# Moving the experts' value sum and the residual of an eight-core kernel's last stage from VectorE to TensorE

## The chip, the cores and the metric

The kernel is one program on all 8 NeuronCores of one Trainium2 chip, two dies of four cores (0 to 3, 4 to 7). The metric is device time of one execution in microseconds, that of the slowest core. The cores exchange nothing: each computes the first block for all 256 tokens and the last stage for 32 tokens of its own, which it writes to its own part of the output.

## What is computed

A first transformer block (gated linear attention, a convolutional feed-forward layer, sparse attention, a second feed-forward layer, a final norm) is followed by a second block (an mLSTM and a forgetting attention side by side) and by a product-key layer of single-neuron experts. Only this last layer concerns the change:

```python
def block(xb):                               # xb: normed tokens
    ...
    ids = jnp.take_along_axis(cand_id, pos, axis=-1).reshape(tb, PEER_HEADS * PEER_TOPK)
    gate = jax.nn.softmax(top_s, axis=-1).reshape(tb, PEER_HEADS * PEER_TOPK)
    u = u_emb[ids]
    act = jax.nn.gelu(jnp.einsum('ted,td->te', u, xb), approximate=False)
    w = (gate * act).astype(xb.dtype)
    return jnp.einsum('te,ted->td', w, v_emb[ids])
...
h_res = h_res + _peer(_rmsnorm(h_res, norm_ffn[layer]), ...)
```

There are 8 heads with 16 experts each, so 128 experts a token; both tables have 16384 rows of 1024 fp32 numbers (4 KB).

## The kernel before, in words

The program is written by hand: each engine has its own list of instructions (`block.tensor`, `block.vector`, `block.scalar`, `block.gpsimd`, `block.sync`), and semaphores order them. Up to some 895 us the weights are streamed from HBM through a ring of seven 512 KB slots, and TensorE (PE) multiplies. Then the last stage begins.

**Layout of the last stage.** A core's 32 tokens (`OWN`) stand four times (`HPC`) in the 128 partitions: partition 32*b + t belongs to token t and to two of the eight heads. So a partition needs 32 experts (2 * `PK`), and one *row* below is the gather of one expert for each of the 128 partitions: 128 table rows of 4 KB, 512 KB in all, fetched by an indirect DMA that GpSimd (POOL) issues (L1690). There are 32 rows of `peer_u` (n = 0 to 31) and then 32 rows of `peer_v` (n = 32 to 63; value row e is n = 32 + e). They go through a ring of 20 slots (`GRING`): POOL issues row n once VectorE (DVE) has counted `used` up to n - 19, that is, once row n - 20 was read. Each slot has a semaphore `rows_in` that rises when its row is complete.

**Keys.** For each of the 32 rows of `peer_u` DVE multiplies the row by the token's features and sums (L2265), one `SCALAR_TENSOR_TENSOR` of 128x1024 a row; ScalarE (ACT) takes the gelu of the first 16 sums once they are there, and of the last 16 at the end (L1634).

**Values.** DVE then multiplies gelu and gate into `wexp` (L2269, two pieces of 16) and adds up the value rows: row e is scaled by `wexp[:, e]` and added to one of two accumulators, `x[:, e % 2, :]` (L2276 for the first two, L2279 for the other 30).

**Fold, residual, output.** When all 64 rows are read, PE sums both accumulators over the four strips of partitions by a 128x32 matrix of ones and zeros (`con("fold")`): eight matmuls 128x32 by 128x256 that write quarter s of the features to partitions 32*s to 32*s + 31 of PSUM bank 3 (L1316). DVE adds the residual `x_own` to each quarter (L2282, four instructions of 32x256), and the SyncE queue (SP) writes the output in two transfers of 32x512, each after two of the four additions (L738). PE has no other work from the spread of the tokens over the partitions (L1309) to the fold.

`strip(bank, s, 256)` is the 32-partition strip s of a PSUM bank, `quarter(s)` the columns 256*s to 256*s + 255. `keep_busy(bank, count)` issues `count` matmuls of the 128x128 identity by 128x256 constants into a bank that nobody reads (L421); the kernel uses it in earlier stages where PE would stand still.

An fp32 matmul shows as two MATMUL records and two LDWEIGHTS records in the trace.

Of the kernel before, what the change touches and what calls it, by code (L numbers as in the profile page):

```python
# [22 lines left out]
ALU = mybir.AluOpType  # L23
# [175 lines left out]
def build(nc, stream, params, consts, own, keys, g_final, g_ffn2, peer_u, peer_v, x_in, meta_in, out):  # L199
# [5 lines left out]
    with ctx:  # L205
# [98 lines left out]
        (x_own, _, xsn, xgain, x_rep), _ = carve(NKEY * SEQ - 5 * D, D, D, D, D, D)  # L304
        gathered = arena[:, 0:GRING * D].rearrange("p (s n) -> p s n", n=D)
# [396 lines left out]
        def strip(bank, s, width):  # L702
            return ps[s * OWN:(s + 1) * OWN, bank, 0:width]
# [12 lines left out]
        def _(sp):  # L716
# [19 lines left out]
            for half in range(2):  # L736
                sp.wait_ge(fin_ok, 2 * half + 2)
                sp.dma_start(out[:, half * 512:(half + 1) * 512], x_rep[0:OWN, half * 512:(half + 1) * 512]).then_inc(out_sem, 16)  # L738
            sp.wait_ge(out_sem, 32)
# [3 lines left out]
        def _(pe):  # L743
# [568 lines left out]
            pe.wait_ge(used, 4 * PK)  # L1312
            pe.wait_ge(rep_ok, 1)
            for a in range(2):
                for s in range(HPC):
                    last = nc.tensor.matmul(strip(3, s, QUARTER), con("fold"), x[:, a, quarter(s)], start=(a == 0), stop=(a == 1),  # L1316
                                            tile_position=(0, s * OWN))
            last.then_inc(fold_done, 1)
# [319 lines left out]
        def _(pool):  # L1638
# [45 lines left out]
            for n in range(4 * PK):  # L1684
                if n in READY:
                    pool.wait_ge(ids_ok, READY.index(n) + 1)
                if n >= GRING:
                    pool.wait_ge(used, n - GRING + 1)
# [6 lines left out]
        def _(dve):  # L1695
# [564 lines left out]
            dve.wait_ge(rep_ok, 1)  # L2260
            for e in range(2 * PK):
                dve.wait_ge(rows_in[e % GRING], 16 * (e // GRING + 1))
# [4 lines left out]
            for part in range(2):  # L2267
                dve.wait_ge(gelu_ok, part + 1)
                dlink(dve, nc.vector.tensor_tensor(wexp[:, part * PK:(part + 1) * PK], gel[:, part * PK:(part + 1) * PK],  # L2269
                                                   tops[:, part * PK:(part + 1) * PK], ALU.mult))  # L2270
            for e in range(2 * PK):
                n = 2 * PK + e
                acc = x[:, e % 2, :]
                dve.wait_ge(rows_in[n % GRING], 16 * (n // GRING + 1))
                if e < 2:
                    nc.vector.tensor_scalar(acc, gathered[:, n % GRING, :], wexp[:, e:e + 1], None, ALU.mult).then_inc(used, 1)  # L2276
                else:
                    dve.wait_ge(used, n - 1)
# [140 lines left out]
```

## Time and profile before

| | us |
|---|---|
| median of 3 runs (lowest, highest) | 1020.95 (1020.32, 1021.82) |
| the profiled execution | 1022.05 |
| its span on core 1, the slowest | 1020.2 |
| spans of the 8 cores | 1010.3 to 1020.2 |
| busy on core 1: PE, DVE, ACT, POOL | 848.0, 688.0, 466.5, 112.2 |

The profile is of the profiled execution, whose time is 1.85 us longer than its span. Each core's times count from its own first instruction. DMA moved 173.22 MB on core 1; 39.33 MB of it went through the queue of POOL. Rows of the trace are shown below, ahead of the prediction.

### The profile page before, as it was taken

The numbers are of one execution on the slowest core, as the hardware profiler recorded it, in microseconds if no ns is written. First come the engines' busy times: TensorE is split into PE (matmuls) and PEld (weight loads), VectorE is DVE, ScalarE is ACT, GpSimd is POOL, SyncE is SP. The second block draws the span as 40 slices with busy tenths as digits, with TensorE's granted clock in tenths as the row PEclk, the third lists the DMA queues.
The fourth block names the chain that finished last, engine by engine and source line by source line (L and its number), as shares of the span: only waits on it lengthen the run. The fifth ranks groups of instructions, "written<-read, shape, count | busy, mean of one in ns | idle before, by whom it ended". The sixth has DMA issues, their size and how long they took to land.

```text
span 1020.2 us, 14070 instructions; the slowest of 8 cores (1010.3 to 1020.2 us)
## 1 busy us (share of the span) xinstructions
PE 848.0 (83%) x5544; PEld 704.4 (69%) x5544; DVE 688.0 (67%) x1191; ACT 466.5 (46%) x820; POOL 112.2 (11%) x119
## 2 busy tenths in 40 slices
PE   5999999999999989889999999999999996610000
PEld 5877578999999889657668899999978763200000
DVE  4585457777777888765335777777778554187588
ACT  4464355555555657775545655555564534010000
POOL 1000000000000027200000000000000001047770
PEclk9999999999999999999899999999999996665555
DMA  9455034666666536272005665666653439549994
GB/s 281 121 184 171 15 106 133 181 187 186 188 186 186 177 86 185 82 207 62 1 1 174 194 188 185 186 190 182 187 195 109 126 100 317 211 144 339 334 336 170
DMA packets 48194, 173.22 MB, mean 170 GB/s; under 512 B 5520, under 2 KB 6672, under 8 KB 47744
## 3 DMA queue, kind: packets, MB, share of 16 engines
q1 hardware_dynamic: 36528, 129.85, 42.2%
q0 software_dynamic: 10800, 39.33, 11.5%
q10 hardware_dynamic: 800, 3.14, 1.0%
q8 instruction: 44, 0.72, 0.3%
q14 instruction: 22, 0.18, 0.1%
HBM read 171.12 MB, written 0.13 MB: 168 GB/s over the span
## 4 chain that ended last, share of the span: by engine, by line
PE 65%; DVE 17%; issue 7%; ACT 6%; DMA 3%; another core or an unknown queue 1%; SPq 0%; ACTq 0%; DVEq 0%
PE ps L605 11%; PE ps L592 10%; PE ps L593 10%; PE ps L594 10%; PE ps L629 9%; DVE ring_lo L572 3%; DMA ring<-stream 3%; DVE xn L2265 2%; DVE x L2279 2%; PE ps L1058 1%; PE ps L1287 1%; PE ps L922 1%; PE ps L1032 1%; PE ps L858 1%
## 5 line engine op out<-in xcount | busy, mean ns | idle before, releaser
L592 PE MATMUL ps<-ffn_x_hi,ffn_hi 128*128 128x256 f32 x704 | 198.4, 282 | 2.3 <-DVE ffn_x_lo L471 2.3
L593 PE MATMUL ps<-ffn_x_lo,ffn_hi 128*128 128x256 f32 x704 | 198.5, 282 | 0.0
L594 PE MATMUL ps<-ffn_x_hi,ring_lo 128*128 128x256 f32 x704 | 198.3, 282 | 0.0
L572 DVE TENSOR_TENSOR ring_lo<-ring,ffn_hi 128x1024 fp32r<-128x1024 f32 x132 | 157.5, 1221 | 0.0
L565 ACT ACTIVATE ffn_hi<-ring 128x1024 fp32r<-128x1024 f32 x132 | 138.6, 1053 | 38.8 <-PE ps L605 38.8
L592 PEld LDWEIGHTS ps<-ffn_x_hi,ffn_hi 128*128 128x128 f32 x704 | 133.2, 189 | 4.8 <-issue 3.0
L593 PEld LDWEIGHTS ps<-ffn_x_lo,ffn_hi 128*128 128x128 f32 x704 | 132.7, 188 | 1.8
L594 PEld LDWEIGHTS ps<-ffn_x_hi,ring_lo 128*128 128x128 f32 x704 | 133.1, 189 | 0.0
L1342 ACT ACTIVATE arena<-ps,prm 128x256 f32<-128x256 f32 x88 | 49.7, 565 | 137.0 <-PE ps L594 136.8
L572 DVE TENSOR_TENSOR ring_lo<-ring,early_hi 128x1024 fp32r<-128x1024 f32 x53 | 69.1, 1310 | 45.3 <-ACT early_hi L565 45.0
L1316 PE MATMUL ps<-x,cst 128*32 128x256 f32 x16 | 1.9, 634 | 115.8 <-DVE x L2279 115.8
L1706 DVE SCALAR_TENSOR_TENSOR arena<-ps,prm,arena 128x255 f32<-128x255 f32 x88 | 42.5, 482 | 65.9 <-ACT arena L1342 65.7
L565 ACT ACTIVATE early_hi<-ring 128x1024 fp32r<-128x1024 f32 x53 | 55.9, 1064 | 59.0 <-PE ps L629 32.0
L1316 PEld LDWEIGHTS ps<-x,cst 128*32 128x32 f32 x16 | 0.6, 158 | 117.1 <-DVE x L2279 116.6
L605 PE MATMUL ps<-ffn_hi,hT_hi 128*128 128x512 f32 x176 | 55.3, 395 | 0.7 <-DVE hT_lo L615 0.5
L605 PE MATMUL ps<-ffn_hi,hT_lo 128*128 128x512 f32 x176 | 55.1, 394 | 0.0
L605 PE MATMUL ps<-ring_lo,hT_hi 128*128 128x512 f32 x176 | 54.9, 392 | 0.0
L2265 DVE SCALAR_TENSOR_TENSOR xn<-arena 128x1024 f32<-128x1024 f32 x32 | 38.7, 1252 | 16.9 <-remote 13.4
L1681 POOL DMA_DIRECT2D arena<-stream x8 | 4.4, 560 | 413.5 <-DVE x L536 320.5
L1709 DVE SCALAR_TENSOR_TENSOR arena<-ps,prm,arena 128x254 f32<-128x254 f32 x88 | 42.4, 482 | 3.1
L1646 POOL TENSOR_TENSOR xn<-nsa_x_hi,nsa_x_lo 128x2048 f32<-128x2048 f32 x1 | 4.6, 4603 | 344.8 <-DVE nsa_x_lo L471 344.8
L1690 POOL DMA_INDIRECT arena<-peer_u,ids x32 | 33.1, 1034 | 54.3 <-DVE ids L2228 45.9
(539 smaller groups left out, 1925.2 us busy)
## 6 DMA issues: line engine op xcount, KB each, us to landing
ring<-stream SPq DMA_DIRECT2D x241, 512.0 KB, 4.2
arena<-stream POOLq DMA_DIRECT2D x8, 512.0 KB, 7.7
prm<-params SPq DMA_DIRECT2D x1, 1124.0 KB, 12.6
cst<-consts SPq DMA_DIRECT2D x1, 1033.0 KB, 15.8
x<-x_in ACTq DMA_DIRECT2D x2, 512.0 KB, 5.3
arena<-keys ACTq DMA_DIRECT2D x1, 1024.0 KB, 8.6
early<-stream POOLq DMA_DIRECT2D x2, 512.0 KB, 16.6
arena<-arena SPq DMA_DIRECT2D x4, 128.0 KB, 4.1
```

The source lines that it names most:

```text
L565: nc.scalar.activation(W_HI[name][tile % HI], ring[:, n % RING, :], ACT.Copy).then_inc(hi_ok, 1)
L572: nc.vector.tensor_tensor(ring_lo[:, n % RING, :], ring[:, n % RING, :], W_HI[name][tile % HI].bitcast(F32), ALU.subtract).then_inc(lo_ok, 1)
L592: nc.tensor.matmul(ps[:, bank, 0:width], w_hi[:, c, :], x_hi[:, c, :], start=(c == 0), stop=False)
L593: nc.tensor.matmul(ps[:, bank, 0:width], w_hi[:, c, :], x_lo[:, c, :], start=False, stop=False)
L594: last = nc.tensor.matmul(ps[:, bank, 0:width], w_lo[:, c, :], x_hi[:, c, :], start=False, stop=(c == KC - 1))
L605: last = nc.tensor.matmul(ps[:, ROWB[t][half], :], a, w[:, half * 512:(half + 1) * 512], start=st, stop=sp_)
L629: last = nc.tensor.matmul(ps[0:a.shape[1], pair[half], :], a, w[:, half * 512:(half + 1) * 512], start=(k == 0 and i == 0), stop=(k == KC ...
L1342: nc.scalar.activation(dst, ps[:, s, 0:SEQ], ACT.Identity, bias=cw[:, f, s, 3:4], scale=cw[:, f, s, 2:3]).then_inc(c0_done, 1)
L1690: pool.indirect_dma_start(gathered[:, n % GRING, :], None, peer_u if n < 2 * PK else peer_v, bass.IndirectOffsetOnAxis(ap=ids[:, e:e + 1], ...
L1706: nc.vector.scalar_tensor_tensor(dst[:, 1:SEQ], ps[:, s, 0:SEQ - 1], cw[:, f, s, 1:2], dst[:, 1:SEQ], ALU.mult, ALU.add).then_inc(dve_step, 1)
L1709: nc.vector.scalar_tensor_tensor(dst[:, 2:SEQ], ps[:, s, 0:SEQ - 2], cw[:, f, s, 0:1], dst[:, 2:SEQ], ALU.mult, ALU.add).then_inc((cg_done ...
L2265: nc.vector.scalar_tensor_tensor(product[:, (e % 2) * D:(e % 2 + 1) * D], gathered[:, e % GRING, :], 1.0, x_rep, ALU.mult, ALU.mult, accum ...
```

## The change

The value rows are summed by PE instead of DVE, in PSUM bank 3, where the residual is put first.

- DVE builds the weights for PE: `foldw[p, e, t]` = `fold[p, t] * wexp[p, e]`, 16 experts at a time in one `TENSOR_TENSOR` of 128x512 (`fold_weights`), the first half ahead of key row 19, the second after key row 31. They lie in `x[:, 0, :]`, where one accumulator was. The 32 instructions of L2276 and L2279 go.
- PE first puts the residual into the bank (four matmuls with the 32x32 identity), and then for each value row, when it is complete, multiplies: four matmuls 128x32 by 128x256, one for each quarter, all 32 rows into the same sum. For rows 16 to 30 two `keep_busy` matmuls stand ahead of these four. The fold of eight matmuls goes.
- POOL's last 12 issues (n = 52 to 63) wait for PE (`pq_done`) instead of DVE (`used`) to have read the slot.
- At the end DVE copies the 128x256 sum out of PSUM in one instruction, and SP issues four transfers of 32x256 instead of two of 32x512.

```diff
+        foldw = x[:, 0, :]
...
-            for half in range(2):
-                sp.wait_ge(fin_ok, 2 * half + 2)
-                sp.dma_start(out[:, half * 512:(half + 1) * 512], x_rep[0:OWN, half * 512:(half + 1) * 512]).then_inc(out_sem, 16)
-            sp.wait_ge(out_sem, 32)
+            sp.wait_ge(fin_ok, 1)
+            for s in range(HPC):
+                sp.dma_start(out[:, quarter(s)], x_rep[s * OWN:(s + 1) * OWN, 0:QUARTER]).then_inc(out_sem, 16)
+            sp.wait_ge(out_sem, 16 * HPC)
...
-            pe.wait_ge(used, 4 * PK)
             pe.wait_ge(rep_ok, 1)
-            for a in range(2):
+            foldwv = v3(foldw, OWN)
+            for s in range(HPC):
+                last = nc.tensor.matmul(strip(3, s, QUARTER), ident[0:OWN, 0:OWN], x_own[0:OWN, quarter(s)], start=True, stop=False,
+                                        tile_position=(0, s * OWN))
+            last.then_inc(own_done, 1)
+            pe.wait_ge(own_done, 3)
+            for e in range(2 * PK):
+                n = 2 * PK + e
+                if e % PK == 0:
+                    pe.wait_ge(xsn_ok, 3 + e // PK)
+                pe.wait_ge(rows_in[n % GRING], 16 * (n // GRING + 1))
+                if PK <= e < 2 * PK - 1:
+                    keep_busy(5, 2)
                 for s in range(HPC):
-                    last = nc.tensor.matmul(strip(3, s, QUARTER), con("fold"), x[:, a, quarter(s)], start=(a == 0), stop=(a == 1),
-                                            tile_position=(0, s * OWN))
-            last.then_inc(fold_done, 1)
+                    last = nc.tensor.matmul(strip(3, s, QUARTER), foldwv[:, e, :], gathered[:, n % GRING, quarter(s)],
+                                            start=False, stop=(e == 2 * PK - 1), tile_position=(0, s * OWN))
+                last.then_inc(pq_done if e < 2 * PK - 1 else fold_done, 1)
...
-                if n >= GRING:
+                if n >= GRING + 2 * PK:
+                    pool.wait_ge(pq_done, n - GRING - 2 * PK + 2)
+                elif n >= GRING:
                     pool.wait_ge(used, n - GRING + 1)
...
+            def fold_weights(part):
+
+                dve.wait_ge(gelu_ok, part + 1)
+                dlink(dve, nc.vector.tensor_tensor(wexp[:, part * PK:(part + 1) * PK], gel[:, part * PK:(part + 1) * PK],
+                                                   tops[:, part * PK:(part + 1) * PK], ALU.mult))
+                nc.vector.tensor_tensor(v3(foldw, OWN)[:, part * PK:(part + 1) * PK, :], bcast(con("fold").unsqueeze(1), PK, OWN),
+                                        bcast(wexp[:, part * PK:(part + 1) * PK].unsqueeze(2), PK, OWN), ALU.mult).then_inc(xsn_ok, 1)
+
             for e in range(2 * PK):
+                if e == PK + 3:
+                    fold_weights(0)
                 dve.wait_ge(rows_in[e % GRING], 16 * (e // GRING + 1))
...
-            for e in range(2 * PK):
-                n = 2 * PK + e
-                acc = x[:, e % 2, :]
-                dve.wait_ge(rows_in[n % GRING], 16 * (n // GRING + 1))
-                if e < 2:
-                    nc.vector.tensor_scalar(acc, gathered[:, n % GRING, :], wexp[:, e:e + 1], None, ALU.mult).then_inc(used, 1)
-                else:
-                    dve.wait_ge(used, n - 1)
-                    nc.vector.scalar_tensor_tensor(acc, gathered[:, n % GRING, :], wexp[:, e:e + 1], acc, ALU.mult, ALU.add).then_inc(used, 1)
+            fold_weights(1)
             dve.wait_ge(fold_done, 1)
-            for s in range(HPC):
-                nc.vector.tensor_tensor(x_rep[0:OWN, quarter(s)], strip(3, s, QUARTER), x_own[0:OWN, quarter(s)], ALU.add).then_inc(fin_ok, 1)
+            nc.vector.tensor_copy(x_rep[:, 0:QUARTER], ps[:, 3, 0:QUARTER]).then_inc(fin_ok, 1)
```

The order of PE's instructions at the end of the program, before (names are tensors, `rows_in3` the semaphore of slot 3; in brackets what an instruction waits for):

```order
L1309 MATMUL ps<-arena,cst 128x512 [waits xsn_ok]
L1309 MATMUL ps<-arena,cst 128x512
L1316 MATMUL ps<-x,cst 32x256 [waits rep_ok,used]
L1316 MATMUL ps<-x,cst 32x256 x7
L205 UNCONDITIONAL_BRANCH
```

The last rows of the same place in the changed kernel, value rows 28 to 31 (L422 is `keep_busy` there, L1328 the value sum):

```order
L422 MATMUL ps<-cst 128x256 [waits rows_in0]
L422 MATMUL ps<-cst 128x256
L1328 MATMUL ps<-arena,x 32x256 x4
L422 MATMUL ps<-cst 128x256 [waits rows_in1]
L422 MATMUL ps<-cst 128x256
L1328 MATMUL ps<-arena,x 32x256 x4
L422 MATMUL ps<-cst 128x256 [waits rows_in2]
L422 MATMUL ps<-cst 128x256
L1328 MATMUL ps<-arena,x 32x256 x4
L1328 MATMUL ps<-arena,x 32x256 [waits rows_in3]
L1328 MATMUL ps<-arena,x 32x256 x3
L205 UNCONDITIONAL_BRANCH
```

PE had one wait for all rows, and eight matmuls; now it waits for every row, and from row 16 to row 30 the fillers stand behind that wait and ahead of the row's own four matmuls.

DVE's last instructions in the changed kernel, from key row 30 on (L2290 is the key sum there, L2279 and L2281 the weights, L2294 the copy):

```order
L2290 SCALAR_TENSOR_TENSOR xn,arena<-arena 128x1024 [waits used,rows_in10]
L2290 SCALAR_TENSOR_TENSOR xn,arena<-arena 128x1024 [waits used,rows_in11]
L2279 TENSOR_TENSOR arena<-arena 128x16 [waits gelu_ok]
L2281 TENSOR_TENSOR x<-cst,arena 128x512 [waits dve_step]
L2294 COPY arena<-ps 128x256 [waits fold_done]
L205 UNCONDITIONAL_BRANCH
```

After the second half of the weights DVE now has nothing but the copy; the 32 instructions that read the value rows are gone from it.

## Rows read from the trace of the kernel before

**Rows 1.** Spans and mean granted clock of the two slowest cores.

```profile
core 1: 1020.2 us, clock 0.911
core 2: 1019.2 us, clock 0.912
```

**Rows 2.** Core 1, chain that ended last: start us, us, engine, tile, line.

```profile
1013.03 1.29 DVE x L2279
1014.37 1.98 PE ps L1316 x16
...
1017.71 0.43 DVE arena L2282
```

**Rows 3.** Core 1, groups by line, 890 to 1021: busy us, mean ns | idle before.

```profile
L2265 DVE SCALAR_TENSOR_TENSOR xn<-arena 128x1024 f32<-128x1024 f32 x32 | 38.7, 1252 | 16.9 <-remote 13.4 <-DVE xn L2265 1.7 <-issue 1.7
...
L2279 DVE SCALAR_TENSOR_TENSOR x<-arena,x 128x1024 f32<-128x1024 f32 x30 | 36.9, 1282 | 2.6 <-DVE x L2279 1.8 <-issue 0.7
...
L2190 DVE COPY arena<-ps 128x256 f32<-128x256 f32 x2 | 0.8, 420 | 8.6 <-PE ps L1287 8.6
```

**Rows 4.** Core 1, timeline: start us, us, engine, line, operation [idle before <-releaser].

```profile
912.89 0.69 DVE L2224 TENSOR_TENSOR arena<-arena,cst 128x512 f32<-128x512 f32 x1
...
926.03 0.94 POOL L1690 DMA_INDIRECT arena<-peer_u,ids  x1 [0.27 <-issue]
...
991.16 1.19 POOL L1690 DMA_INDIRECT arena<-peer_v,ids  x1 [0.27 <-issue]
...
993.89 20.42 DVE L2279 SCALAR_TENSOR_TENSOR x<-arena,x 128x1024 f32<-128x1024 f32 x17 [0.17 <-DVE x L2279]
1014.37 1.93 PE L1316 MATMUL ps<-x,cst 128*32 128x256 f32 x16 [115.77 <-DVE x L2279]
```

**Rows 5.** Core 2, timeline of DVE.

```profile
992.11 1.28 DVE L2279 SCALAR_TENSOR_TENSOR x<-arena,x 128x1024 f32<-128x1024 f32 x1 [0.25 <-DMA arena<-peer_v,ids]
994.65 18.72 DVE L2279 SCALAR_TENSOR_TENSOR x<-arena,x 128x1024 f32<-128x1024 f32 x15 [1.26 <-DMA arena<-peer_v,ids]
```

**Rows 6.** DMA in 40 slices: core 1, 1008 to 1012; core 2, 1001 to 1013.

```profile
GB/s 82 41 123 0 82 82 0 82 41 41 82 41 41 82 0 41 41 0 41 41 0 41 0 41 41 0 41 41 0 41 41 0 41 0 0 0 0 0 0 0
...
GB/s 410 396 423 437 382 437 437 423 410 437 423 437 410 410 382 396 328 259 300 287 246 178 109 96 109 109 55 27 27 27 27 27 27 27 27 14 0 27 0 0
```

**Rows 7.** Core 1, windows: length, busy PE, PEld, DVE, ACT, POOL; PEclk, DMA share, GB/s.

```profile
862.00:870.00 8.00, 6.21 (x94) 3.15 (x98) 2.26 (x10) 2.42 (x6) 0.00 (x0) 0.50 0.99 345
...
872.00:873.00 1.00, 1.00 (x20) 0.53 (x16) 0.00 (x0) 0.00 (x0) 0.00 (x0) 0.73 1.04 328
...
889.00:890.00 1.00, 1.00 (x12) 0.23 (x8) 0.00 (x0) 0.00 (x0) 0.00 (x0) 0.69 0.00 0
...
974.00:991.00 17.00, 0.00 (x0) 0.00 (x0) 15.52 (x14) 0.00 (x0) 13.66 (x13) 0.50 1.00 336
992.00:1003.00 11.00, 0.00 (x0) 0.00 (x0) 10.39 (x9) 0.00 (x0) 0.35 (x1) 0.50 0.97 346
1003.00:1014.00 11.00, 0.00 (x0) 0.00 (x0) 11.00 (x10) 0.00 (x0) 0.00 (x0) 0.50 0.30 123
```

**Rows 8.** Core 1, timeline of PE: dense stretches, and fillers at the upper clock.

```profile
754.95 6.74 PE L421 MATMUL ps<-cst 128*128 128x256 f32 x30
...
868.21 5.34 PE L1265 MATMUL ps<-ring,arena 128*32 128x256 f32 x56 [0.38 <-DVE arena L2168]
...
884.33 4.48 PE L1287 MATMUL ps<-ring,arena 128*32 128x512 f32 x18 [0.52 <-DVE arena L2183]
```

**Rows 9.** Core 1, timeline of PE: neighbours that use different parts of the array.

```profile
475.00 0.38 PE L1036 MATMUL ps<-shiftT,pick_r 48*128 48x256 f32 x1
475.32 0.39 PE L1038 MATMUL ps<-q_two,k_hi 128*128 128x256 f32 x1
475.54 0.28 PE L1038 MATMUL ps<-q_two,k_lo 128*128 128x256 f32 x1
...
852.46 1.08 PE L1202 MATMUL ps<-ring,xo 128*32 128x128 f32 x16 [0.77 <-DMA ring<-stream]
853.48 0.80 PE L1208 MATMUL ps<-arena,cst 128*128 128x128 f32 x2
```

**Rows 10.** Core 1, the output transfers: durations of the issues, and issue to landing.

```profile
L738 SPq DMA_DIRECT2D out<-arena x2: 340/350/361, 1017.3 to 1018.2; - x2
...
DMA to landing us min/median/max: 1.6/1.7/1.7
```

More of the change, by code:

```diff
@@ L2266, in _ @@
                                                accum_out=dots[:, e:e + 1]).then_inc(used, 1)
[L2267 to L2270, printed above, removed]
-            for e in range(2 * PK):
-                n = 2 * PK + e
-                acc = x[:, e % 2, :]
-                dve.wait_ge(rows_in[n % GRING], 16 * (n // GRING + 1))
-                if e < 2:
-                    nc.vector.tensor_scalar(acc, gathered[:, n % GRING, :], wexp[:, e:e + 1], None, ALU.mult).then_inc(used, 1)
-                else:
-                    dve.wait_ge(used, n - 1)
-                    nc.vector.scalar_tensor_tensor(acc, gathered[:, n % GRING, :], wexp[:, e:e + 1], acc, ALU.mult, ALU.add).then_inc(used, 1)
+            fold_weights(1)
             dve.wait_ge(fold_done, 1)
-            for s in range(HPC):
-                nc.vector.tensor_tensor(x_rep[0:OWN, quarter(s)], strip(3, s, QUARTER), x_own[0:OWN, quarter(s)], ALU.add).then_inc(fin_ok, 1)
+            nc.vector.tensor_copy(x_rep[:, 0:QUARTER], ps[:, 3, 0:QUARTER]).then_inc(fin_ok, 1)
 def column_tiles(w, dst):
```

## Prediction

> **What bounds the kernel now.** The cores come first, since the time is that of the slowest: core 1 with 1020.2 us and core 2 with 1019.2 [rows 1]. The chain of core 1 shows what stands at the end: the last value sum on DVE, PE's fold, DVE's four additions, and the output [rows 2]. Up to there DVE is never idle for long: in the 11 us from 1003 it is busy for all 11, while the DMA engines work for 0.30 of that time [rows 7]. So on core 1 the last stretch is DVE's, 17 value sums in 20.42 us, 1.20 each, ending at 1014.31 [rows 4]. The DMA view says how far ahead of it the data is: on core 1 the last packet of a gather lies in slice 33 of 40, before 1011.3 [rows 6].
>
> Core 2 differs. Its last 15 sums take 18.72 us from 994.65, 1.25 each, so the last one starts at 1012.09 [rows 5]; the last gather packet lies in slice 36, before 1011.8 (the later one belongs to no gather: the queue view counts one instruction fetch there) [rows 6]. DVE starts the last row 0.3 to 0.6 us after its last packet, so here the landing sets the end. With about 0.4 us from packet to start, core 1's last row is there at 1011.7, 1.3 us before DVE takes it up [rows 2].
>
> From 974 to 1003 the DMA engines are at 1.00 and 0.97 of their time with 336 and 346 GB/s [rows 7]. A faster reader of the rows does not make them land sooner; it can win only what lies behind the landing. PE's clock is at 0.50, its lower level of 1.2 GHz, in all these windows, where PE does nothing [rows 7].
>
> **The end of the program.** Before, on core 1, 1014.31 to the end of the span are 5.9 us: fold 1.98 with its hand-over, additions to 1018.14 (the last starts at 1017.71, 0.43 long) [rows 2], then 2.06 for the last transfer (issue 0.34, landing 1.7 from the issue [rows 10], end of program). On core 2 the 1.28 us of the last sum come on top, so its landing is followed by 1019.2 - 1012.09 = 7.1 us. After the change, once PE has finished: one hand-over of 0.07 as after the fold, one copy of 128x256 from PSUM at 0.42 [rows 3], and four issues in place of one: the last leaves three issues of 0.35 later [rows 10], 3 * 0.35 + 2.06 = 3.11. Together 3.60. Two transfers more could also cost nothing beyond the first (2.06) or a whole landing each; I take the issues.
>
> **PE's work for a row.** One strip group of four matmuls: the 16 records of the fold, two groups, last 1.93 us at 1.2 GHz [rows 4], of which about 0.2 is the end of the last matmul, so 0.85 a group, and half of that, 0.43, at 2.4 GHz. Rows 0 to 15 cost only this, less than the 1.25 to 1.5 us between rows, and nothing at the end. DVE's first `fold_weights`, about 1.1 us with its 128x512 operation at 0.69 [rows 4], falls where DVE's key sums wait 16.9 us in total [rows 3], and the second is ready 20 us ahead of row 16: both cost nothing. The residual matmuls run in the long stretch in which PE is idle: nothing. POOL's last 12 issues now wait for PE's rows 0 to 11, which have no fillers and are read as they land; nothing stands behind them in POOL's queue, nor behind PE's waits for rows in PE's.
>
> Rows 16 to 30 also carry two fillers. At the upper level 30 records, 15 fillers, take 6.74 us [rows 8]: 0.45 each, 0.90 a row. And PE changes from the whole array to strips and back in each of these rows. A change costs something: records that follow each other in the same shape start 0.22 us apart (475.32, 475.54), where the shape changes 0.32 apart (475.00, 475.32) [rows 9], so 0.10 a change, 0.20 a row. (At the lower level the same shows: the 128*128 record starts 0.06 us before the strips' last one ends [rows 9].) Sum: 0.90 + 0.43 + 0.20 = **1.53 us a row** at 2.4 GHz, some 2.8 at 1.2. No row shows fillers and strips in alternation; the bounds are 1.33, if the changes hide behind the filler, and 1.65, if nothing of neighbouring records overlaps.
>
> The Trainium skill (TensorEngine Tiling (Array Packing), Key Properties) says that a change of tiling mode drains TensorE. Taken at its word a record would start only where the one before ends: 0.38 apart instead of 0.32 by the records above, 30 changes, 1.8 us more in all. The trace still shows an overlap of 0.06 across a change, so the row decides.
>
> **The clock.** When row 16 comes, PE has been working about 0.85 of every 1.25 to 1.5 us. A stretch like that, 6.21 of 8 us busy, stayed at 0.50 [rows 7]. In two dense stretches the clock rose after they began: begun at 868.21 [rows 8], it rose within the window 872 to 873 (mean 0.73); begun at 884.33, within 889 to 890 (0.69) [rows 7]. A mean of 0.73 puts the step at 872.54 and one of 0.69 at 889.62: 4.3 and 5.3 us after the start. I take 4.8, in which PE does 1.7 rows instead of 3.1 and falls 2.2 us behind; bounds 0 (already up) and 3.
>
> **Sum.** On core 2 row 16 starts at 992.11, when it lands [rows 5]. PE: 992.11 + 15 * 1.53 + 2.2 + last row 0.6 (0.43 and its end) = 1017.9, against 1012.7 had it kept up with the landing. With 3.60 the core ends at 1021.5, before 1019.2: 2.3 later. On core 1 row 16 is not seen to land; DVE takes it at 995.09 (993.89 and 1.20), and with core 2's pace back from 1011.7, 15 rows at 1.25, it lands at 993.0. PE ends at 993.0 + 22.95 + 2.2 + 0.6 = 1018.75, the core at 1022.3, 2.1 later; 4.2 later if row 16 lands only at 995.09. So the slowest core goes from 1020.2 to 1022.3, and the profiled execution from 1022.05 to 1024.15. The three runs' median is 1.1 below that execution; 1020.95 + 2.1 = **1023.0 us**. The term that decides is not an engine's busy time: DVE handed a row over every 1.20 to 1.25 us, PE needs 1.53.
>
> **Rivals.**
> - *The clock is up when row 16 comes, or its row costs 1.35* (no change). Then 2.2 or 15 * 0.18 = 2.7 us fall away: 1020.3 to 1020.8. For it: bursts of rows ahead of row 16 make PE dense earlier. Against: the 8 us above.
> - *PE keeps up* (faster). If row 16 lands 5 us earlier on the slow cores, as it may on core 1 where landings are hidden behind DVE, or both relief terms above come together, PE ends with the last landing: core 2 at 1012.09 + 0.6 + 3.6 = 1016.3, 3.9 below 1020.2, less some lag: **1017.4**. It decides at 1012.1 - 15 * 1.53 - 2.2 = 986.9 for the landing of row 16, or at a row price under 1.25 with the clock up. Against it: row 16 on core 2 landed at 992.11 and the next 15 within 20 us.
> - *POOL, no longer beside DVE, lets rows land sooner*. POOL's issue takes 0.94 us at its quickest and 1.19 at its last [rows 4]; 12 issues, 3 us sooner, 1020.0. Against: DMA share of 1.00 while POOL issues and 0.97 for 11 us after [rows 7]; the queue is never empty. The Trainium skill (SBUF — State Buffer, Who interferes with whom) says that a DVE instruction with two SBUF inputs contends with a GpSimd one that reads SBUF. Those key and value sums have two such inputs, and the longer issues agree with it; the DMA share says that it costs no landing.
> - *The clock does not rise at all* (far slower): 15 * 2.8 + 1.1 + 3.6 after 993.0 is 1039.7, so 1040. Both dense stretches in the rows rose.
> - *The change is not what it says*: the sum would leave DVE, but the end would not. That is the forecast itself; the wait moves from DVE's sums to PE's queue.
>
> **Chances.** 0.2% is 2.0 us, about what a measurement here can tell from no change. Forecast 0.46 (row 16 and clock within their bounds give 1021.5 to 1026: 0.35 slower, 0.11 no change), rival one 0.26 (0.21 no change, 0.03 faster, 0.02 slower), rival two 0.20 (faster), POOL 0.05 (half faster, half no change), clock 0.03 (slower). Faster 0.25, same 0.35, slower 0.40. The range takes in rival two at 1017.4 and row 16 at 995.09 with 1.65 a row: 1020.95 + 4.2 + 1.8 = 1027, cut to 1026, leaving the clock case out. The likeliest case alone: 1021.5 to 1026.
>
> **What would show it.** Right: on the slow cores PE in one dense run from row 16 to the end, 1.5 us a row, clock 0.50 for its first 4 to 5 us and then 1.00, the last matmul 3 to 7 us after the last gather packet, then about 3.6 us to the end. DVE would be idle through the value rows, and the DMA share as before. Wrong: PE idle between rows in the last 10 us, and its last matmul within 1.5 us of the last packet; then the end is the landing plus 4.2. A row price of 1.35 or 1.65 would show in the pitch of the fillers; a clock of 0.50 to the end would show in the windows.

## The result, and the profile after

The changed kernel took 1030.08 us (median of 7 runs, 1027.2 to 1034.18) against 1021.82 for the kernel before on the same chip (1019.89 to 1026.69): a ratio of 1.0073 as estimated from all runs, with a 95% interval of 1.005 to 1.0096. In a second set it was 1.0049 (1.0029 to 1.007). Runs in which one half of the cores showed a lower granted clock and a longer span are left out throughout. By these ratios it is slower by 5 to 7.5 us; the forecast was 1023.0, a ratio of 1.0020, and 1030.08 lies above its range.

The profiled execution took 1030.54 us. Its two slowest cores, one in each half of the chip (they answer to [rows 1]):

```profile
core 0: 1028.7 us, clock 0.920
...
core 4: 1027.1 us, clock 0.920
```

The timeline of core 0 from value row 16 on (start us, us, engine, line, operation; L422 is the fillers, L1328 a row's four strip products):

```profile
997.66 2.04 PE L422 MATMUL ps<-cst 128*128 128x256 f32 x4 [0.26 <-DMA arena<-peer_v,ids]
999.64 1.08 PE L1328 MATMUL ps<-arena,x 128*32 128x256 f32 x8
1000.65 2.08 PE L422 MATMUL ps<-cst 128*128 128x256 f32 x4
1002.66 0.64 PE L1328 MATMUL ps<-arena,x 128*32 128x256 f32 x8
...
1006.49 1.13 PE L422 MATMUL ps<-cst 128*128 128x256 f32 x4
1007.55 0.64 PE L1328 MATMUL ps<-arena,x 128*32 128x256 f32 x8
1008.12 1.13 PE L422 MATMUL ps<-cst 128*128 128x256 f32 x4
...
1023.85 1.07 PE L1328 MATMUL ps<-arena,x 128*32 128x256 f32 x16
1024.99 0.42 DVE L2294 COPY arena<-ps 128x256 f32<-128x256 f32 x1 [55.59 <-PE ps L1328]
1025.44 1.75 SPq L739 DMA_DIRECT2D out<-arena  x4
```

After 997.66 no row has a wait: PE is dense to its end at 1024.92. From filler to filler is 1.63 us (1006.49 to 1008.12), at the upper clock. Before, DVE took a row every 1.20 to 1.25 us here [rows 4, 5]. Windows of the same core (length, busy time and records of PE, PEld, DVE, ACT, POOL; PEclk, DMA share, GB/s):

```profile
974.00:991.00 17.00, 8.92 (x68) 1.60 (x64) 0.00 (x0) 0.00 (x0) 12.74 (x14) 0.50 1.00 330
997.00:1001.00 4.00, 3.74 (x17) 1.72 (x14) 0.00 (x0) 0.00 (x0) 0.00 (x0) 0.50 1.02 415
1001.00:1004.00 3.00, 3.00 (x16) 1.66 (x15) 0.00 (x0) 0.00 (x0) 0.00 (x0) 0.73 0.81 332
1004.00:1015.00 11.00, 11.00 (x84) 5.51 (x83) 0.00 (x0) 0.00 (x0) 0.00 (x0) 1.00 0.23 93
1016.00:1024.00 8.00, 8.00 (x64) 4.18 (x60) 0.00 (x0) 0.00 (x0) 0.00 (x0) 1.00 0.00 0
```

In the 8 us from 1016 PE is busy for all 8 and the DMA engines for none: the end waits for PE alone. The gathers end in this row of 40 slices (core 0, 1015 to 1016): its last value is a packet that starts at 1015.79 and takes 0.16 us:

```profile
GB/s 164 0 0 0 0 0 164 0 0 0 0 0 164 0 0 0 0 0 0 164 0 0 0 0 0 164 0 0 0 0 0 164 0 0 0 0 0 0 0 0
```

So PE ends 9.0 us behind the data on core 0. Core 4 is stranger: its last packet ends at 1009.65, PE ends at 1023.25, 13.6 us later. Its timeline ahead of row 16:

```profile
980.09 1.08 PE L1328 MATMUL ps<-arena,x 128*32 128x256 f32 x8 [0.17 <-issue]
982.21 1.06 PE L1328 MATMUL ps<-arena,x 128*32 128x256 f32 x3 [1.04 <-issue]
984.16 0.64 PE L1328 MATMUL ps<-arena,x 128*32 128x256 f32 x2 [0.89 <-issue]
985.56 0.58 PE L1328 MATMUL ps<-arena,x 128*32 128x256 f32 x1 [0.76 <-issue]
986.98 1.27 PE L1328 MATMUL ps<-arena,x 128*32 128x256 f32 x2 [0.83 <-issue]
990.46 1.28 PE L1328 MATMUL ps<-arena,x 128*32 128x256 f32 x2 [2.21 <-issue]
992.56 0.58 PE L1328 MATMUL ps<-arena,x 128*32 128x256 f32 x1 [0.82 <-issue]
993.96 3.64 PE L1328 MATMUL ps<-arena,x 128*32 128x256 f32 x29 [0.82 <-issue]
997.53 1.89 PE L422 MATMUL ps<-cst 128*128 128x256 f32 x4
```

The records come one, two or three at a time, inside a row's eight, where no wait stands between them, and "issue" says that the profile shows nothing that PE waits for. Then 29 come in one run. Such idle times of over 0.3 us add up, from row 0 to row 16, to 8.4 to 13.2 us on each of the cores 4 to 7, and none on cores 0 to 3.

### The profile page after: what moved, and what is told of

Its sections match the earlier page's. It is cut to its first block, busy times and chain, and to the rows that moved or that the text cites. A ratio compares the mean times of both kernels' runs of the same rounds, so it can differ in the third digit from the quotient of the medians.

```text
span 1028.7 us, 14624 instructions; the slowest of 8 cores (1008.5 to 1028.7 us)
## 1 busy us (share of the span) xinstructions
PE 891.7 (87%) x5852; PEld 721.7 (70%) x5852; DVE 648.9 (63%) x1158; ACT 466.4 (45%) x820; POOL 112.9 (11%) x119
## 4 chain that ended last, share of the span: by engine, by line
PE 67%; DVE 12%; ACT 7%; POOL 6%; DMA 5%; issue 3%; SPq 0%; ACTq 0%; DVEq 0%
PE ps L606 11%; PE ps L593 10%; PE ps L594 10%; PE ps L595 10%; PE ps L630 9%; POOL arena L1704 6%; DVE ring_lo L573 3%; DMA ring<-stream 3%; DMA arena<-peer_v,ids 2%; PE ps L422 2%; PE ps L1059 1%; ACT ps L1447 1%; PE ps L1328 1%; PE ps L1033 1%; PE ps L1288 1%
## 5 line engine op out<-in xcount | busy, mean ns | idle before, releaser
L1328 PE MATMUL ps<-arena,x 128*32 128x256 f32 x256 | 27.7, 520 | 81.5 <-DMA arena<-peer_v,ids 81.1
L1328 PEld LDWEIGHTS ps<-arena,x 128*32 128x32 f32 x256 | 5.9, 124 | 100.9 <-issue 75.7
L422 PE MATMUL ps<-cst 128*128 128x256 f32 x218 | 55.4, 397 | 0.3 <-DMA arena<-peer_v,ids 0.3
L422 PEld LDWEIGHTS ps<-cst 128*128 128x128 f32 x218 | 40.4, 195 | 12.0 <-issue 7.3
L2290 DVE SCALAR_TENSOR_TENSOR xn<-arena 128x1024 f32<-128x1024 f32 x32 | 38.6, 1226 | 13.9 <-DMA arena<-peer_u,ids 13.7
L1704 POOL DMA_INDIRECT arena<-peer_u,ids x32 | 38.7, 1209 | 54.6 <-DVE ids L2242 45.2
```

The costliest lines, as they stand in the source:

```text
L422: nc.tensor.matmul(ps[:, bank, 0:SEQ], ident, con("cos") if moving is None else moving, start=True, stop=True)
L1328: last = nc.tensor.matmul(strip(3, s, QUARTER), foldwv[:, e, :], gathered[:, n % GRING, quarter(s)], start=False, stop=(e == 2 * PK - 1), ...
L1704: pool.indirect_dma_start(gathered[:, n % GRING, :], None, peer_u if n < 2 * PK else peer_v, bass.IndirectOffsetOnAxis(ap=ids[:, e:e + 1], ...
```

## The experiments

The theories at the start. *Price*: with two fillers a row costs PE more than the transfers' pace, so PE falls behind and ends late. *Supply*: on some cores PE gets its instructions late ahead of row 16, and the fillers then leave no time to catch up. Against both: the transfers themselves end later. That one fell without a run in the mean of the eight cores: from POOL's first issue to the last gather packet takes 109.0 us before and 109.3 after. On core 0 alone it takes 109.0 and 114.3, but 115.6 too in the run below in which VectorE reads the rows as before (the end alone), so the long transfer there does not need the change.

Two readings are used besides the ratio, each for cores 0 to 3 and for cores 4 to 7. *Span* is the mean span of the four cores over the runs compared, less that of the kernel before in the same set (standard error of each difference 0.4 to 1.3 us). *Lag* is the time from the end of the last gather packet to PE's end, the mean of four cores in the one profiled run. Four kernels (no, one, strip and early fillers) ran in one set, four (the change, two queues, one product, idle products) in a second, two in a third; each of these three sets had a chip of its own.

```
                         ratio to before, 95%       span us        lag us
                                                   0-3   4-7      0-3   4-7
kernel before                                                     4.9   3.6
change, first profile    1.0073 (1.005..1.0096)                   6.4   8.9
e5_after_again           1.0049 (1.0029..1.007)   +4.5  +2.5     10.5   4.6
e1_no_fill               0.998  (0.9954..1.0006)  -2.9  -2.2      1.4   1.5
e2_one_fill              0.9983 (0.9963..1.0003)  -1.6  -1.2      1.4   4.4
e3_strip_fill            0.9998 (0.9978..1.0017)  -1.4  +0.6      1.4   2.2
e4_fill_early            0.9987 (0.9962..1.0011)  -1.3  -2.4      1.2   1.7
e8_one_product           1.002  (0.9998..1.0043)  +1.1  +2.8      4.9   4.3
e10_idle_products        1.0037 (1.0017..1.0057)  +3.5  +2.4      7.6   4.3
e7_end_alone             0.9991 (0.9961..1.002)   +0.5  +0.2      4.1   3.7
e6_two_queues            0.997  (0.9952..0.9989)  -3.5  -2.1      1.3   1.4
e9_strips_two_queues     0.9995 (0.9964..1.0026)  -1.2  -3.0      1.1   1.0
```

**Without fillers.**

```diff
-                if PK <= e < 2 * PK - 1:
-                    keep_busy(5, 2)
```

> The two filler products ahead of rows 16 to 30 are left out; nothing else changes. Theory (the fillers make a row cost PE 1.63 us, more than the transfers' pace, so PE ends behind them): without fillers a row is four strip products and PE waits for each row again, so PE's end falls within 1.5 us of the last gathered packet on every core, the span ends 5 to 6 us behind that packet (10.6 us in the median with the change, 7.4 before), and the run is 4 to 8 us faster than the change and 0 to 3 us faster than the kernel before. Rival A (the row is slow for another reason, such as PE's waits or the late supply of its instructions): the span still ends 8 us or more behind the last packet on most cores, and the time stays at or above that of the kernel before. Rival B (the clock falls to 1.2 GHz and rows back up): rows of 0.85 us against a landing pace of about 1.25 us, so no backlog and the same result as the theory.

The timeline of core 0 at its end (L1326 is the row's four products):

```profile
1010.39 1.08 PE L1326 MATMUL ps<-arena,x 128*32 128x256 f32 x8 [0.28 <-DMA arena<-peer_v,ids]
1011.63 1.08 PE L1326 MATMUL ps<-arena,x 128*32 128x256 f32 x8 [0.16 <-DMA arena<-peer_v,ids]
1012.93 1.08 PE L1326 MATMUL ps<-arena,x 128*32 128x256 f32 x8 [0.22 <-DMA arena<-peer_v,ids]
1014.18 2.28 PE L1326 MATMUL ps<-arena,x 128*32 128x256 f32 x16 [0.17 <-DMA arena<-peer_v,ids]
1016.53 0.42 DVE L2292 COPY arena<-ps 128x256 f32<-128x256 f32 x1 [48.35 <-PE ps L1326]
```

Every row is released by its DMA again, one each 1.26 us (1010.39 to 1014.18 in three), and even at the lower clock a row of 1.08 fits. The span ends 4.8 to 5.4 us behind the last packet on all cores, 5.3 in the median, where it was 10.8 with the change and 7.5 before. The theory of the price held, and the fillers are the whole loss: without them the change gains 2.2 us behind the landing, and the mean spans are 2.9 and 2.2 us shorter than before. The ratio alone, 0.998 (0.9954 to 1.0006), is not clear of 1.

**One filler.**

```diff
-                    keep_busy(5, 2)
+                    keep_busy(5, 1)
```

> One filler product ahead of rows 16 to 30 in place of two. Theory (a filler is worth about 0.45 us at 2.4 GHz and the row's other cost is fixed): rows of 1.15 to 1.25 us at 2.4 GHz, about the pace of the landing, so the span ends 5.5 to 8 us behind the last gathered packet, and the time lies within 2 us of the kernel before. Rival (the supply of PE's instructions or the waits set the pace, not the fillers): rows stay at 1.5 us or more and the span ends 9 us or more behind the last packet, as with two fillers.

Rows took 1.20 us at the upper clock (one filler 0.63 from its start to the row's, then 0.57), as expected. The span ended 4.8 to 5.6 us behind the last packet on cores 0 to 3 and 5, mostly less than the 5.5 to 8 expected, but 8.4 to 10.1 on cores 4, 6 and 7; cores 4 to 7 had the idle times without a releaser. At 1.20 a row just keeps pace; it cannot make good a late start.

**Fillers in the shape of the strips.**

```diff
-                    keep_busy(5, 2)
+                    for s in range(2 * HPC):
+                        nc.tensor.matmul(strip(5, s % HPC, QUARTER), foldwv[:, e, :], gathered[:, n % GRING, quarter(s % HPC)],
+                                         start=True, stop=True, tile_position=(0, s % HPC * OWN))
```

> The two full-width fillers are replaced by eight strip products of the same shape as the row's own (two groups of four, 256 columns, into another bank), so PE never changes between shapes inside rows 16 to 30; the filler bank's contents are not used. Theory (part of the row's 1.63 us, some 0.3 us, is paid at the change between full-width and strip products): rows of 1.28 to 1.33 us at 2.4 GHz, that is three groups of 0.43, and the span ends 6 to 8 us behind the last packet. Rival (each instruction has a fixed price or each row a fixed wait): rows of 1.6 us or more, since there are twelve products in place of six.

Core 0, timeline (L1327 is the eight filler strips, L1330 the row):

```profile
1006.50 1.05 PE L1327 MATMUL ps<-arena,x 128*32 128x256 f32 x16
1007.36 0.61 PE L1330 MATMUL ps<-arena,x 128*32 128x256 f32 x8
1007.79 1.05 PE L1327 MATMUL ps<-arena,x 128*32 128x256 f32 x16
```

Three groups in 1.29 us, 0.43 each, with twelve instructions; the two full-width fillers and one group took 1.63 with six. A filler alone is 0.43 too (in the change's trace two records, 0.216 apart), so the difference, 0.34 us, is what the two changes of shape cost in a row: the rival (a price for each instruction) falls. The span ends 5.1 to 6.6 us behind the last packet, at the lower edge of what was expected or under it. Over the runs little of that is left: cores 4 to 7, which have the idle times in this set, are 0.6 us later than with the kernel before (standard error 0.6).

**Fillers on the early rows.**

```diff
-                if PK <= e < 2 * PK - 1:
+                if e < PK:
```

> The two fillers stand ahead of rows 0 to 15 instead of 16 to 30. Theory (what hurts is PE's lag at the end): the early rows may fall behind, at 2.8 us each at 1.2 GHz or 1.63 at 2.4, but from row 16 on a row costs 0.43 to 0.85 us and the lag is made good before the last row, so the span ends 5 to 6.5 us behind the last packet and the time is that of the run without fillers within 2 us. Rival (the fillers harm by delaying the buffers' release and so the transfers): the transfers themselves end later by several microseconds, and the time is above that of the kernel before.

The span ends 4.8 to 5.3 us behind the last packet on seven cores, 6.7 on core 4, and the time is that of the run without fillers within the intervals. Fillers, 32 here in place of 30, cost next to nothing where rows still come after them that PE does faster than they land.

**The change once more.** The kernel is unchanged.

> The changed kernel once more, beside the others of this set, so that the mean span of its eight cores and the lag of each core can be set against theirs. Theory (row price 1.63 us, and on cores 4 to 7 a late start of row 16 through missing PE instructions): the span ends 9 to 13 us behind the last gathered packet, cores 4 to 7 some 2 us later in the mean than cores 0 to 3, and the short idle times of PE that end with no releaser appear on cores 4 to 7 alone; time 1.004 to 1.010 of that of before. Rival (the first profile caught one odd execution): lags spread alike over both halves of the cores.

The time and the lags came again, but the halves had changed places: here cores 0 to 3 have the idle times (7.7 to 12.9 us each) and lag 10.5 us, and cores 4 to 7 have none and lag 4.6. So what I had put down to cores 4 to 7 belongs to one half or the other and changes with the set: cores 4 to 7 in the first profile and the set without fillers, cores 0 to 3 in this set and the third. As the sets ran on different chips, it may as well go with the chip as with the time. Over the ten runs the half with idle times is 4.5 us later than before, the other 2.5; the difference, 2.0, has a standard error of 0.9. The profiled run shows more between them than the mean of the runs.

**Fewer products ahead of row 16.**

```diff
-                for s in range(HPC):
+                for s in range(1 if e < PK else HPC):
```

> The change with its fillers, but rows 0 to 15 have one strip product in place of four; three quarters of those rows' sums are left out of the result. Theory (on cores 4 to 7 PE runs short of instructions in rows 0 to 15 and so begins row 16 late): with 48 products fewer the short idle times without a releaser vanish ahead of row 16 or shrink below 3 us in sum, and cores 4 to 7 lag 6 to 7.5 us behind the last packet as cores 0 to 3 do (8.9 and 6.5 with the change). Rival (the fillers alone make the lag, and the idle times only fall into waits for rows that were late anyway): cores 4 to 7 still lag 8 to 9 us in the mean.

On the half that has the idle times in this set, cores 0 to 3, the lag falls from 10.5 to 4.9 us, and over the runs the span by 3.4 us (from +4.5 to +1.1). On the other half, where the same work was left out, it goes from 4.6 to 4.3, and the span from +2.5 to +2.8: the smaller work by itself is worth nothing. The idle times shrank to 3.5, 5.4, 0.6 and 7.8 us, on three cores not below the 3 us expected, and end at 977 to 986 instead of 985 to 999. Row 16 starts 21.9 to 24.4 us ahead of the last packet, as on the other half (21.6 to 23.3). The time is 3.3 us shorter than the change's in this set (standard error 1.4). The theory of the supply held in what it says of the end, with the halves changed about: it is the late row 16 that costs time.

**Products in PE's idle time ahead of row 0.**

```diff
             pe.wait_ge(own_done, 3)
+            for s in range(64):
+                nc.tensor.matmul(ps[0:OWN, 5, 0:OWN], ident[0:OWN, 0:OWN], ident[0:OWN, 0:OWN], start=True, stop=True)
```

> The change with 64 small products (32x32x32, into the filler bank, their result unused) put into PE's idle time ahead of row 0, so that every later instruction stands 64 places further back in PE's program; the time itself is not in the path. Theory A (the shortage of instructions on cores 4 to 7 begins at a fixed place of the program): the idle times without a releaser move to before row 0 or into the first rows, and are gone from rows 6 to 15; cores 4 to 7 lag like cores 0 to 3. Theory B (PE has a fixed number of instructions at hand when row 0 arrives, and gets new ones slowly while the transfers are busy): the idle times begin after the same count of products behind row 0 as before (some 22 to 45), and the lag of cores 4 to 7 stays about 2 us above that of cores 0 to 3.

Theory A fell, and the lags are theory B's, 3.3 us apart, with idle times of 5.2 to 11.7 us in rows 0 to 15 of cores 0 to 3 as before. The fixed count of theory B is not shown: the first idle time comes 4 to 20 products behind the start of row 0, with the change in this set it came after 16 to 32. But the 64 products themselves show more than either theory asked. They wait for no semaphore and read only constants. Core 3, timeline:

```profile
894.26 5.76 PE L1321 MATMUL ps<-cst 32*32 32x32 f32 x103
900.36 0.21 PE L1321 MATMUL ps<-cst 32*32 32x32 f32 x1 [0.33 <-issue]
901.11 0.30 PE L1321 MATMUL ps<-cst 32*32 32x32 f32 x2 [0.54 <-issue]
902.59 0.26 PE L1321 MATMUL ps<-cst 32*32 32x32 f32 x2 [1.18 <-issue]
...
918.71 0.21 PE L1321 MATMUL ps<-cst 32*32 32x32 f32 x1 [2.70 <-issue]
921.62 0.21 PE L1321 MATMUL ps<-cst 32*32 32x32 f32 x1 [2.71 <-issue]
```

The same products on core 4:

```profile
893.94 7.03 PE L1321 MATMUL ps<-cst 32*32 32x32 f32 x128
```

And the windows of core 3, then of core 4:

```profile
895.00:900.00 5.00, 5.00 (x94) 4.95 (x92) 4.62 (x18) 0.00 (x0) 2.70 (x3) 0.50 0.22 50
900.00:905.00 5.00, 1.08 (x8) 0.72 (x7) 4.79 (x25) 0.00 (x0) 3.92 (x5) 0.50 0.94 253
```

```profile
895.00:900.00 5.00, 5.00 (x98) 5.00 (x97) 4.62 (x19) 0.00 (x0) 2.93 (x3) 0.50 0.24 70
900.00:905.00 5.00, 0.97 (x19) 0.83 (x16) 4.76 (x25) 0.00 (x0) 3.75 (x4) 0.50 0.98 265
```

On core 3 a product's records follow each other at once until 900, while the DMA engines are at 0.22, and come 0.7 to 2.9 us apart when the share is at 0.94. Core 2 shows the same, with 12.2 us of idle time in the 64 products against 33.3 on core 3. So neither the rows nor the waits for them are needed for the idle times: PE stands still ahead of instructions that wait for nothing, once the gathers fill the DMA engines. That it has its next instruction late is the reading that is left, and not itself seen.

These products do not set the halves apart as sharply as rows 0 to 15 do. On core 4 all 128 records run dense into the same traffic (0.98), but the last of them ends 2.6 us after the first gather packet. On cores 2 and 3 the idle times begin 2.2 and 1.4 us after that packet. On cores 0 and 1, of the same half, the products end 1.3 and 1.1 us after it, without idle times.

**The end alone.** The kernel before, with only the residual and the end changed.

```diff
+            for s in range(HPC):
+                last = nc.tensor.matmul(strip(3, s, QUARTER), ident[0:OWN, 0:OWN], x_own[0:OWN, quarter(s)], start=True, stop=False,
+                                        tile_position=(0, s * OWN))
+            last.then_inc(own_done, 1)
+            pe.wait_ge(own_done, 3)
             pe.wait_ge(used, 4 * PK)
...
-                nc.vector.tensor_tensor(x_rep[0:OWN, quarter(s)], strip(3, s, QUARTER), x_own[0:OWN, quarter(s)], ALU.add).then_inc(fin_ok, 1)
+            nc.vector.tensor_copy(x_rep[:, 0:QUARTER], ps[:, 3, 0:QUARTER]).then_inc(fin_ok, 1)
```

> The kernel before with one part of the change alone: VectorE still adds the rows, the fold still follows, but the residual is put into the bank by PE ahead of time, and one copy and four transfers end the program in place of four additions and two transfers. Theory (the gain of the run without fillers comes from the rows on PE, some 2.2 us, and the end behind PE is worth next to nothing): the span ends 3.75 to 3.9 us behind PE, as before (3.83 to 3.93), still 7.3 to 7.6 us behind the last packet, and the time is within 0.15% of that of before. Rival (the end is worth the 0.3 us or more of the prediction): 3.6 us or less behind PE.

The span ends 3.80 to 3.84 us behind PE and 7.5 behind the last packet (9.2 on core 3): the end is worth nothing that can be measured, and the gain of the run without fillers is the rows' on PE.

**Two queues for the output, no fillers.** ScalarE issues two of the four transfers.

```diff
-            for s in range(HPC):
+            for s in range(HPC // 2):
                 sp.dma_start(out[:, quarter(s)], x_rep[s * OWN:(s + 1) * OWN, 0:QUARTER]).then_inc(out_sem, 16)
...
+            act.wait_ge(fin_ok, 1)
+            for s in range(HPC // 2, HPC):
+                act.dma_start(out[:, quarter(s)], x_rep[s * OWN:(s + 1) * OWN, 0:QUARTER]).then_inc(out_sem, 16)
```

> No fillers, and two of the four output transfers issued by ScalarE, two by SyncE. Theory (four issues of 0.35 us stand in a row at the end): the span ends 0.5 to 0.8 us sooner behind PE than with one queue (3.1 to 3.3 us in place of 3.8), 4.6 to 4.8 us behind the last packet, and the time is 0.996 to 0.998 of that of before. Rival (the last transfer's landing is bound by its own 1.7 us after a shared queue, or ScalarE starts as late): 3.7 us or more behind PE, no gain over the run without fillers.

Core 0, the end of the timeline:

```profile
1021.34 0.42 DVE L2295 COPY arena<-ps 128x256 f32<-128x256 f32 x1 [48.63 <-PE ps L1326]
1021.79 0.83 SPq L739 DMA_DIRECT2D out<-arena  x2
1021.79 0.86 ACTq L1647 DMA_DIRECT2D out<-arena  x2
```

Both queues start at once, and the issues take 0.83 and 0.86 us in place of 1.75. The span ends 3.07 to 3.11 us behind PE, 0.7 sooner, a little better than expected. This is the one version whose interval lies below the kernel before: 0.997 (0.9952 to 0.9989), a gain of 0.3%.

**Two queues, and one strip group as filler.**

```diff
+                if PK <= e < 2 * PK - 1:
+                    for s in range(HPC):
+                        nc.tensor.matmul(strip(5, s, QUARTER), foldwv[:, e, :], gathered[:, n % GRING, quarter(s)],
+                                         start=True, stop=True, tile_position=(0, s * OWN))
```

> Output transfers on two queues, and ahead of rows 16 to 30 one group of four strip products as filler (into the filler bank, unused), so that a row is two groups, 0.86 us at 2.4 GHz and 2.1 at 1.2 by the rows at either clock. Theory (what decides is whether a row costs PE less than the transfers' pace of 1.25 us): PE waits for rows again, no lag, the last row at 2.4 GHz, and the span ends 4.0 to 4.5 us behind the last packet on cores where PE has its instructions, as little as without fillers or 0.4 us less; where PE runs short of instructions at most 2 us more. Time 0.995 to 0.998 of that of before. Rival (any filler work costs, by delaying the rows at the low clock until it rises): 1 us or more behind the run with two queues and no fillers on most cores.

Core 1, timeline (L1327 the filler, L1330 the row):

```profile
1011.40 0.64 PE L1327 MATMUL ps<-arena,x 128*32 128x256 f32 x8 [0.17 <-DMA arena<-peer_v,ids]
1011.86 0.61 PE L1330 MATMUL ps<-arena,x 128*32 128x256 f32 x8
1012.85 0.64 PE L1330 MATMUL ps<-arena,x 128*32 128x256 f32 x8 [0.38 <-DMA arena<-peer_v,ids]
```

A filled row of 0.9 us waits for its data again, the last row runs at the upper clock, and the span ends 4.1 to 4.3 us behind the last packet on every core, 0.4 less than with two queues alone in the median, cores with idle times (0 to 3 here) included. The rival falls in the profile. The ratio, 0.9995 (0.9964 to 1.0026), cannot tell this kernel from the kernel before or from the run above.

## Why the prediction was wrong

The direction was right and the mechanism (PE's price for a row decides, against the pace at which rows land) was shown by the runs with no, one and strip fillers. The size was not. By its steps:

**The landing.** It sets the end where nobody lags, and the change leaves it alone: held in the mean of the cores (core 0 stands further down). The rival of rows that land sooner because POOL is freed falls with 109.0 and 109.3 us.

**The end of the program**, forecast 3.60 behind PE, measured 3.81 on core 0. Hand-over and copy were as forecast; the four issues take 1.75 in all (0.36 to 0.42 each), not 0.35 each. A small miss of 0.2, and the gain at the end is 0.1 or less instead of 0.3.

**The price of a row**, forecast 1.53, measured 1.63, inside the bounds. The group is 0.43 and a filler 0.43; the two changes of shape cost 0.34, not the 0.20 that [rows 9] had given. Over 15 rows the dearer row is 1.5 us, a term of the sum that was set too small. The rule of the Trainium skill that the prediction weighed (TensorEngine Tiling (Array Packing), Key Properties: a change of tiling mode drains TensorE) would have given 0.12 a row more than the forecast, 1.65; the measured row sides with the rule. A pair of neighbours of different shape early in the program was too distant a row for this alternation.

**The clock**, forecast up 4.8 us after row 16 begins, at a loss of 2.2. On core 0 a mean of 0.73 in 1001 to 1004 puts the step at 1002.6, 5.0 us after 997.66; from there to PE's end are 27.26 us, less 15 * 1.63 and 0.6 leaves 2.2. Held. Of the rivals, "clock already up" is not what happened there, "never rises" neither.

**Row 16 starts when it has landed.** This is the step that failed, for the second set at least, where it can be followed. Forecast, it started 18.3 to 19.6 us ahead of the last packet. On the eight core profiles of the change where PE had its instructions (cores 0 to 3 of the first, 4 to 7 of the second) it was 18.3 to 23.6, 21.2 in the mean, and PE's lag 2.4 to 9.0, 5.5 in the mean: no more than the forecast's 6 to 7.4, the dearer row being made up by an earlier start. That these two misses cancel is luck. Over the runs such a half is 2.5 us later than before, where the forecast had 2.1 to 2.3. On the eight others row 16 started only 16.7 us ahead in the mean, down to 12.1, the lag was 9.7, and the half is 4.5 us later over the runs. The time is that of the slowest core: in the second set that was core 0 or 2 in 8 runs of 10, both of the late half, and its span rose by 5.5 us on average (1023.5 to 1029.0). Of these 2.1 were forecast, 0.4 more show on the half with its instructions, 2.0 (standard error 0.9) are what the late half has above it, and the remaining 1.0, by subtraction, would come of taking the latest of cores that now differ more. The prediction said of rows 0 to 15 "nothing at the end"; it had PE's work in them right and took for granted that PE would go through them as they land. The kernel before showed nothing of this, since PE did nothing in that stretch. With the early rows' products cut to a quarter the ratio is 1.002 (0.9998 to 1.0043), near the forecast's 1.0020.

In the first profile the slowest core was core 0, without idle times, and there the supply explains nothing. Its end lies 7.2 us behind the forecast's for core 2 (1028.7 against 1021.5): 4.1 because its last packet came at 1015.9 and not at 1011.8, 2.9 by a lag of 9.0 in place of 6.1 (1.5 of it the dearer row, the rest a row 16 only 18.3 us ahead), 0.2 by the end. A late landing there does not need the change: with the kernel before core 0 is the slowest in 11 of 29 and 11 of 32 runs of the first two of the later sets, with spans up to 1027.4 and 1028.8, which at its 7.5 us behind the last packet would be landings near 1020 and 1021 (an estimate). So the forecast, built on one profiled run, had the landing of the slowest core as fixed where it differs from run to run. How the first set's 7.5 us divide over its runs, and why core 0 was the slowest in 5 of the 7, stays open.

What stays open is where the idle times come from. That they need neither rows nor waits is shown by the 64 products that wait for nothing; that PE's instructions are late is the reading left. Which part of their way would be slow is not seen. The Trainium skill (Runtime: NRT & Kernel Launch, Instruction fetch mechanics) says that an engine's sequencer fetches the next page of its instructions through a DMA queue of its own while it works on the present one, mostly hidden. "Mostly hidden" agrees with one half of the cores and not with the other, at 7.7 to 13.2 us of idle time with the change, if the fetch is the cause. The packets themselves do not show it: the instruction queue whose packets go from 44 to 46 with the change, and so most likely PE's, has in rows 0 to 15 of the first profile one packet of 16 KB on core 4 (984.66, 0.97 us, with idle times on both sides of it) and one on core 0, without idle times (989.44, 0.96 us). What a packet waits before it starts is not in the profile. Why only one half, why now one and now the other (the set or the chip), and whether the recording of the execution itself has a part in it, was not tried.

## What to carry to other kernels

Before work is moved to an idle engine, set its price for one unit, everything in its queue included, against the pace at which the units arrive: what matters is not the sum but whether the last unit finds the engine free, so work that only warms an engine costs least ahead of units that it can still catch up on (and gained nothing measurable here even there). Leave that engine slack for a late start, since a stretch in which it did nothing says nothing of how it will go through instructions there. Where the end is a few small transfers, try two queues that issue side by side: here they ended the program 0.7 us sooner.

## What was not expected of the hardware

- On four of the eight cores PE stood still, 7.7 to 13.2 us in sum over rows 0 to 15 with the change and up to 2.3 us at a time, where the profile shows nothing that it waits for and the gathers fill the DMA engines; on the other four, in the same stretch, not at all. On two cores the same fell on products without any wait (2.7 us at a time, share 0.94). Which half it was differed between the sets.
- A change between full-width and strip products cost 0.17 us at the upper clock (1.63 against 1.29 for two of them), more than the 0.10 that [rows 9] showed for other neighbours.
- The last 11 us of the gathers run at a DMA share of 0.23 (core 0, 1004 to 1015), in the end one packet at a time: the rows' pace of 1.25 us there is not that of the full DMA engines. These last packets, 4 KB each, start 0.155 us apart, and eight of them (128 table rows over 16 engines) make 1.24 us. That would fit one engine working off its share of every row; which engine carries a packet is not shown.
